# The sample's column normalised ahead of the up products from slab 6 on, with 258 columns in place of 260

**Profile.** How to read it: one execution, slowest core, us unless ns; L and a number is a source line. 1 busy time by engine, 2 the same in 40 slices (tenths; PEclk the granted TensorE clock), 3 DMA queues, 4 the chain that set the end, 5 groups by cost and what they waited for, 6 DMA issues and landing times.

```text
span 502.8 us, 9671 instructions; the slowest of 8 cores (500.8 to 502.8 us)
## 1 busy us (share of the span) xinstructions
PE 490.7 (98%) x3711; PEld 466.3 (93%) x3711; DVE 399.7 (79%) x804; ACT 237.4 (47%) x436; POOL 124.7 (25%) x177
## 2 busy tenths in 40 slices
PE   6999999999999999999999999999999999999993
PEld 5999897799999999999999999999999999999993
DVE  3888976889998757955898885998877777778972
ACT  3555242234243155637446674655554555435540
POOL 4000143425342010013444392312221112001110
PEclk9999999999999999999999999999999999999997
DMA  8974999698886112595426665577567975158903
GB/s 206 326 269 129 316 285 281 204 266 268 280 285 203 43 42 85 171 256 163 145 85 170 188 202 176 159 214 210 173 200 197 350 260 168 38 163 314 304 0 85
DMA packets 30366, 99.06 MB, mean 197 GB/s; under 512 B 4208, under 2 KB 6384, under 8 KB 30320
## 3 DMA queue, kind: packets, MB, share of 16 engines
q1 hardware_dynamic: 24976, 80.94, 51.8%
q0 software_dynamic: 3184, 11.28, 7.6%
q10 hardware_dynamic: 2160, 6.21, 4.0%
HBM read 96.84 MB, written 1.58 MB: 196 GB/s over the span
## 4 chain that ended last, share of the span: by engine, by line
PE 95%; DVE 2%; issue 1%; ACT 1%; DVEq 0%
PE banks L1812 17%; PE banks L1813 16%; PE banks L1814 16%; PE banks L1732 10%; PE banks L1733 10%; PE banks L1734 10%; PE banks L1856 2%; PE banks L1747 2%; PE banks L1748 2%; PE banks L1752 2%; PE banks L1656 1%; PE banks L1652 1%; PE banks L1687 1%; ACT E L869 0%; DVE y_sb L1638 0%
## 5 line engine op out<-in xcount | busy, mean ns | idle before, releaser
L1812 PE MATMUL banks<-h_hi,w_lo 128*128 128x260 f32 (+1 forms) x480 | 136.7, 285 | 0.0
L1813 PE MATMUL banks<-h_lo,w_hi 128*128 128x260 f32 (+1 forms) x480 | 135.4, 282 | 0.0
L1814 PE MATMUL banks<-h_hi,w_hi 128*128 128x260 f32 (+1 forms) x480 | 135.3, 282 | 0.0
L1217 DVE TENSOR_TENSOR w_lo<-raw,w_hi 128x1024 fp32r<-128x1024 f32 (+1 forms) x92 | 111.0, 1208 | 24.7 <-ACT w_hi L847 24.2
L847 ACT ACTIVATE w_hi<-raw 128x1024 fp32r<-128x1024 f32 (+1 forms) x92 | 95.4, 1038 | 64.1 <-PE banks L1814 53.8
L1732 PE MATMUL banks<-kw_hi,xp_lo 128*128 128x512 f32 (+2 forms) x312 | 101.5, 325 | 0.0
L1733 PE MATMUL banks<-kw_lo,xp_hi 128*128 128x512 f32 (+2 forms) x312 | 99.7, 319 | 0.0
L1734 PE MATMUL banks<-kw_hi,xp_hi 128*128 128x512 f32 (+2 forms) x312 | 99.6, 319 | 0.0
L1813 PEld LDWEIGHTS banks<-h_lo,w_hi 128*128 128x128 f32 x480 | 90.6, 189 | 0.0
L1814 PEld LDWEIGHTS banks<-h_hi,w_hi 128*128 128x128 f32 x480 | 90.5, 188 | 0.0
L1812 PEld LDWEIGHTS banks<-h_hi,w_lo 128*128 128x128 f32 x480 | 90.3, 188 | 0.0
(11 more groups left out here) (351 smaller groups left out, 813.0 us busy)
## 6 DMA issues: line engine op xcount, KB each, us to landing
raw<-w_up SPq DMA_DIRECT2D x44, 512.0 KB, 4.4
col_w<-ada_cols SPq DMA_DIRECT2D x43, 512.0 KB, 6.8
x_rows<-xr POOLq DMA_DIRECT2D x16, 512.0 KB, 7.6
raw<-w_in SPq DMA_DIRECT2D x16, 512.0 KB, 4.6
raw<-w_down SPq DMA_DIRECT2D x16, 448.0 KB, 6.2
xp_both<-xT ACTq DMA_DIRECT2D x11, 512.0 KB, 5.1
kw_raw<-kvg SPq DMA_DIRECT2D x8, 516.0 KB, 13.6
raw<-w_out SPq DMA_DIRECT2D x8, 512.0 KB, 3.6
```

The lines of the kernel that those rows point to most:

```text
L1217: tt(w_lo[W_SLOT[r]][:, 0:n, :], raw[r % RAW_SLOTS][:, 0:n, :], w_hi[W_SLOT[r]][:, 0:n, :].bitcast(F32), ALU.subtract).then_inc(sem("lo_do ...
L1812: mm(out, wlo[:, kw, :], xhi[:, kx, :], start=start and n == 0, stop=False)
L1813: mm(out, whi[:, kw, :], xlo[:, kx, :], start=False, stop=False)
L1814: ins = mm(out, whi[:, kw, :], xhi[:, kx, :], start=False, stop=stop and n == len(ks) - 1)
```

**Old kernel.**

| what | value |
|---|---|
| time, median of 3 runs | 521.93 us |
| the profiled execution: its own time, its span | 504.53 us, 502.8 us |
| TensorE (PE) busy | 490.7 us, 98% of the span |
| VectorE (DVE) busy | 399.7 us, 79% |
| ScalarE (ACT) busy | 237.4 us, 47% |
| GpSimd (POOL) busy | 124.7 us, 25% |
| share of TensorE in the chain that ended last | 95% |
| TensorE busy from 325.00 to 345.00 us | 20.00 us, granted clock 1.00 |
| TensorE busy from 345.00 to 430.00 us | 85.00 us, granted clock 1.00 |

**Reference program.**

```python
h2 = rmsnorm(x, g_norm2) * (1 + sc2) + sh2
a, bb = jnp.split(h2 @ w_gate_up, 2, axis=-1)      # w_gate_up (1024, 2 * 2816)
x = x + gt2 * ((jax.nn.silu(a) * bb) @ w_down)
```

**Change tried.** From slab 6 on the products take 258 columns. GpSimd multiplies the sample's column by its root and adds the difference of the shifts, splits it in high and low parts, and writes both over the old column in two halves: the first when TensorE has read the first four tiles for slab 5, the second when slab 5 is through. This work stands in GpSimd's program ahead of its third `act_lo` operation. TensorE waits at slab 6 for the first half, and at its fifth tile for the second. VectorE copies the sample's output instead of scaling it. A few semaphores are merged.

```diff
+S_FULL = 6
+        s_hi, s_lo = new("s_hi", [KT], F32R), new("s_lo", [KT], F32R)
@@ GpSimd
+            def sample_columns():
+                pool.wait_ge(sem("rs_c"), 1)
+                link(tsc(h2_t[:, :, 0], h2_t[:, :, 0], rs_c[:, 2:3], None, ALU.mult))
+                link(tt(h2_t[:, :, 0], h2_t[:, :, 0], h2_t[:, :, 2], ALU.add))
+                link(pool.tensor_copy(s_hi[:, :], h2_t[:, :, 0]))
+                link(tt(s_lo[:, :], h2_t[:, :, 0], s_hi[:, :].bitcast(F32), ALU.subtract))
+                for i in range(2):
+                    ks = slice(i * KT // 2, (i + 1) * KT // 2)
+                    pool.wait_ge(*((sem("h2_read"), 1) if i == 0 else (sem("piece_used"), R_UP + S_FULL)))
+                    pool.tensor_copy(h2_hi[:, ks, OWN], s_hi[:, ks].bitcast(F32))
+                    pool.tensor_copy(h2_lo[:, ks, OWN], s_lo[:, ks].bitcast(F32)).then_inc(sem("h2_s"), 1)
             for i in range(FT):
...
+                if i == S_FULL // 2 - 1:
+                    sample_columns()
                 pool.wait_ge(sem("act_hi"), i + 1)
                 tt(act_lo[:, i, :], up_b[:, i % 2, :], act_hi[:, i, :].bitcast(F32), ALU.subtract).then_inc(sem("act_lo"), 1)
@@ VectorE, up_out(s)
-                link(ve.tensor_copy(up_c[:, u, :], ps[:, OWN + 1:OWN + 3]))
-                tt(dst[:, 0:OWN], ps[:, 0:OWN], rs2[:, :], ALU.mult)
-                tsc(dst[:, OWN:NX], ps[:, OWN:NX], rs_c[:, 2:3], up_c[:, u, 1:2], ALU.mult, ALU.add)\
-                    .then_inc(sem("up_evac"), 1)
+                if s < S_FULL:
+                    link(ve.tensor_copy(up_c[:, u, :], ps[:, OWN + 1:OWN + 3]))
+                    tsc(dst[:, OWN:NX], ps[:, OWN:NX], rs_c[:, 2:3], up_c[:, u, 1:2], ALU.mult, ALU.add)
+                else:
+                    ve.tensor_copy(up_c[:, u, 0:1], ps[:, OWN + 1:OWN + 2])
+                    ve.tensor_copy(dst[:, OWN:NX], wide(ps[:, OWN:OWN + 1], 2))
+                tt(dst[:, 0:OWN], ps[:, 0:OWN], rs2[:, :], ALU.mult).then_inc(sem("up_evac"), 1)
@@ TensorE
             def up_product(s, ks, start, stop):
                 r = R_UP + s
-                return product(out_bank(s)[:, 0:NU], w_hi[W_SLOT[r]], w_lo[W_SLOT[r]], h2_hi, h2_lo, ks, start, stop)
+                ready = None
+                if s == S_FULL:
+                    ready = lambda k: pe.wait_ge(sem("h2_s"), KT + 1 + 2 * k // KT)
+                return product(out_bank(s)[:, 0:NU if s < S_FULL else NX], w_hi[W_SLOT[r]], w_lo[W_SLOT[r]], h2_hi, h2_lo, ks,
+                               start, stop, ready)
...
+                elif s == S_FULL - 1:
+                    up_product(s, every[:KT // 2], True, False).then_inc(sem("h2_read"), 1)
+                    up_product(s, every[KT // 2:], False, True).then_inc(sem("piece_used"), 1)
```

More of the change, by code:

```diff
@@ L609, in sample_heads @@
                 link(tt(s_w[:, 15, :], s_w[:, 10, :], wi_s, ALU.mult))
-                tt(s_w[:, 10, :], s_w[:, 8, :], s_w[:, 9, :], ALU.add).then_inc(sem("s_den"), 1)
+                tt(s_w[:, 10, :], s_w[:, 8, :], s_w[:, 9, :], ALU.add).then_inc(sem("s_terms"), 1)
                 link(tt(s_w[:, 11, :], s_w[:, 8, :], vS[:, :], ALU.mult))
@@ L614, in sample_heads @@
                 link(tt(s_w[:, 15, :], s_w[:, 15, :], s_w[:, 10, :], ALU.mult))
-                tt(s_w[:, 9, :], s_w[:, 15, :], s_w[:, 15, :], ALU.mult).then_inc(sem("s_h"), 1)
+                tt(s_w[:, 9, :], s_w[:, 15, :], s_w[:, 15, :], ALU.mult).then_inc(sem("s_terms"), 1)
             def sample_gated():
@@ L742, in _ @@
             act.wait_ge(sem("c_in"), 16)
-            act.wait_ge(sem("pads_set"), 1)
+            act.wait_ge(sem("pads_set"), 2)
             act.activation(c_cols[:, :, 0:2], c_in[:, :, :], ACT.Silu).then_inc(sem("c_silu"), 1)
@@ L1021, in _ @@
             tt, stt, tsc = ve.tensor_tensor, ve.scalar_tensor_tensor, ve.tensor_scalar
-            ve.memset(zeros[:, :].bitcast(F32), 0.0).then_inc(sem("zeros_set"), 1)
+            ve.memset(zeros[:, :].bitcast(F32), 0.0).then_inc(sem("pads_set"), 1)
             ve.memset(c_cols[:, :, :], 0.0).then_inc(sem("pads_set"), 1)
@@ L1475, in sample_over @@
             def sample_over():
-                ve.wait_ge(sem("s_den"), 1)
+                ve.wait_ge(sem("s_terms"), 1)
                 link(stt(out=s_w[:, 9, :], in0=s_w[:, 10, :], scalar=-1.0, in1=s_w[:, 10, :], op0=ALU.mult, op1=ALU.max))
@@ L1482, in sample_center @@
                 ve.wait_ge(sem("st_ps"), 1)
-                ve.wait_ge(sem("s_h"), 1)
+                ve.wait_ge(sem("s_terms"), 2)
                 link(stt(out=s_w[:, 14, :], in0=bank[4][:, S_STAT:S_STAT + H], scalar=-1.0 / P, in1=vsT[:, :, OWN], op0=ALU.mult,
@@ L1647, in _ @@
             mm = pe.matmul
-            pe.wait_ge(sem("zeros_set"), 1)
+            pe.wait_ge(sem("pads_set"), 1)
             def warm(n):
@@ L1807, in product @@
             def product(out, whi, wlo, xhi, xlo, ks, start, stop, ready=None):
+                cols = slice(0, out.shape[1])
                 for n, (kw, kx) in enumerate(ks):
@@ L1811, in product @@
                         ready(kx)
-                    mm(out, wlo[:, kw, :], xhi[:, kx, :], start=start and n == 0, stop=False)
-                    mm(out, whi[:, kw, :], xlo[:, kx, :], start=False, stop=False)
-                    ins = mm(out, whi[:, kw, :], xhi[:, kx, :], start=False, stop=stop and n == len(ks) - 1)
+                    mm(out, wlo[:, kw, :], xhi[:, kx, cols], start=start and n == 0, stop=False)
+                    mm(out, whi[:, kw, :], xlo[:, kx, cols], start=False, stop=False)
+                    ins = mm(out, whi[:, kw, :], xhi[:, kx, cols], start=False, stop=stop and n == len(ks) - 1)
                 return ins
```

**Effect.** Slower: a run takes 1.2% more time than it did.

The changed kernel is slower, by 1.2%. Against the kernel before, run beside it on the same chip, the ratio is 1.0119 with a 95% interval of 1.0101 to 1.0136, about 6.2 us on 521.9. In some executions of either kernel the cores of a die have a lower clock and the kernel takes some 16 us longer, so the ratio compares only the others, 504.84 to 505.51 us before (four executions) and 511.14 and 511.25 us after, and not the medians of all eight, 513.58 us (504.84 to 522.70) before and 527.36 us (511.14 to 528.23) after.

The account below looks back on a forecast made before the run. The prediction took TensorE to bound the up stage, so only matmul distance and new waits count. It added a 3.1 us stall to 521.9 us and took off 0.1 us for the columns: 524.9 us, range 523.3 to 526.3 us.

Parts of the forecast that it names:

- the stall: Up stage, slab 6: due at 320.8 us, TensorE waits for GpSimd's column work until about 323.9 us, 3.1 us lost.
- The order within: GpSimd's chain before slab 6: two operations ahead of VectorE's weight split, two to its end (323.47 us), then links and copies.
- nothing absorbs it: After slab 6: nothing later gives the 3.1 us back, since TensorE has no other idle time.
- VectorE's cheaper evacuation: Up stage: off the path that TensorE bounds, so it does not count in the time.
- the columns: Up stage, 912 matmuls: two columns less take 119.6 instead of 119.7 ns a matmul, 0.1 us saved.
- 521.9 + 3.1 - 0.1: Whole kernel: time before, plus the stall at slab 6, less the columns' saving, 524.9 us.
- The prediction's rival: Up stage: stall under 1 us, each column costs 1/2.4 ns, 0.76 us on 912 matmuls; 522.0 us, no chance of its own.

**Why the prediction was right about the stall and wrong about its price.**

**The main cause.** GpSimd normalises the sample's column only after its second low-part operation, so TensorE, which sets the time, stands still at slab 6 for 2.98 us; its granted clock then falls from 1.00 to 0.50 on five of the eight cores, which cost those 1.5 to 2.7 us more; and the 258-column matmuls are 1.05 ns further apart than those of 260. With the wait alone put into the kernel before, at 3.22 us, the time rose by 1.1% (interval 0.3 to 1.9%); the whole change rose by 1.2% (1.0 to 1.4%). With the column's work one step earlier in GpSimd's program the stall and the low clock were gone and about 1.1 us was left; with 260 columns kept as well, nothing was left (0.9994, 0.9980 to 1.0008).

**Right: where the stall comes from and how long it is.** The prediction had slab 6 wait for GpSimd, which comes to the column only after its second low part, and put 2.7 us from the end of that low part to TensorE's next matmul and a stall of 3.1 us. Measured: 2.59 us and 2.98 us. The order within was not as put: the prediction had two of the four linked operations run ahead of VectorE's weight split and two held to its end, and in the trace all four ran ahead and the copy behind them was held, 1.08 us beside the split in place of 0.19. Either way one wait to the end of the split is in the chain, so the length hardly changed; that it came out this close is in part luck. The Trainium skill, GPSIMD Engine Reference, section 8, "Key points", says that GpSimd shares its SBUF interfaces with VectorE and contends with VectorE instructions with two SBUF inputs; the split has two such inputs, and the trace agrees.

**Right: nothing absorbs it, and VectorE's cheaper evacuation is worth nothing that shows.** Core 2, which kept the full clock, rose by 4.2 us, the stall and the columns and 0.26 us of later arrival in full. With the column's work one step earlier and 260 columns, which keeps that evacuation, the time was that of the kernel before within 1 us.

**Wrong, the step that failed: the sum took a stop of TensorE to cost its length.** It read "521.9 + 3.1 - 0.1", with no term for the clock. After 2.82 us without a matmul core 6 was at 0.50 from 322 to 328 us, its matmuls 0.215 us apart instead of 0.121, and lost 2.7 us; core 2 stood still as long and lost none. The time is that of the slowest core of eight, so it takes the unlucky draw. The two executions of the changed kernel at 511.14 and 511.25 us had slowest cores of 509.3 and 509.5 us at a mean clock of 0.985, while cores at 0.994 had 505.0 to 505.8 us. No trace of these two was kept: that their slowest cores lost the most at half clock is argued from the mean clocks (in the kernel before no core was under 0.989 in its executions of 504.4 to 505.7 us). The wait alone, 3.22 us from start to start and without anything else of the change, cost six of eight cores 1.6 us at half clock; a wait of 1.80 us brought no half clock and cost 2.1 us. The Trainium skill, TensorE: Matmul & The Clock Gate, section "HAM oscillation — how this bites in real kernels", tells of a kernel whose TensorE waits for transfers, is throttled to half clock and starts its next work cold. Core 6 of the changed kernel agrees, at 0.50 when its matmuls began again; other cores did not start cold: with the wait alone core 2 ran its first 13 matmuls at full clock, and only 1.6 us after the restart did the clock fall.

**Wrong in sign, small: the columns.** The prediction compared 260 columns in the up stage (119.7 ns) with 258 in the down stage (119.6 ns) and took 0.1 us off. The down stage's 258 columns are whole rows; the up stage's are 258 of a row of 260. There they took 120.77 ns, 0.95 us more on 912 matmuls. The columns alone in the kernel before gave the same 120.74 to 120.77 ns. The prediction's rival, that each column less saves its share of the clock (0.76 us), has the wrong sign here too.

Together: of the 6.2 us that the ratio gives, 2.98 are the stall and 0.95 the columns, which leaves 2.3 us for the clock, within the 0 to 2.7 us that the traced cores lost. From the forecast's 524.9 us that is 0.1 less stall, 1.05 more for the columns and 2.3 for the clock: 528.1 us, beyond the range's 526.3.

**What to carry to other kernels.**

Work that is moved off the bounding engine has to be ready before that engine comes to it: look in the program order of the helping engine, not at how busy it is, since GpSimd at 25% busy held TensorE for 3 us here and for almost nothing one step earlier. Price a stop of TensorE with the clock it may lose, and by the slowest core rather than the typical one. Before counting on fewer columns, compare matmuls that read the same layout; a stage with another row length says little.

**What the runs showed of the hardware.**

- A stop of TensorE of 2.8 to 2.9 us idle, in a stream otherwise without a break, was followed by half clock on five of eight cores in the changed kernel (0, 1, 4, 6 and 7; not 2, 3 and 5) and on six of eight with the wait alone. After a stop of 1.5 us idle it stayed full on all eight. The same program and the same stop end differently from core to core, in whether the clock falls and in when: before the matmuls began again on core 6 of the changed kernel, 1.6 us after they had on core 2 with the wait alone.
- At half clock the 258-column matmuls are 0.2150 us apart and those of 260 columns 0.2167 us, at full clock 0.121 and 0.120 us: a factor of 1.8, not 2, so half clock costs 0.094 us a matmul. An estimate from these: both half-clock distances are one column a cycle of 1.2 GHz (258/1.2 and 260/1.2 ns), while at 2.4 GHz the same count would be 107.5 and 108.3 ns, 11 to 13 less than measured. So at full clock something other than the number of columns sets the distance, which fits that two columns less saved nothing.
- Streaming 258 of 260 elements of each row took 120.77 ns a matmul, 260 of 260 took 119.72, 260 of 262 (which also moved tiles in memory) took 120.97, and 258 of 258 in the down stage 119.6. The values agree within 0.04 ns between cores. Why is not shown.
- GpSimd's small operations (0.19 to 0.34 us) took 1.0 to 1.4 us when they started beside a weight split of VectorE, and ended with it; one that had started 0.08 us before the split ran its usual 0.21 us. In the changed kernel this cost 0.9 of the 2.98 us.
